# Where the last tile's residual lives, where six down-projection steps stand, and who stores the last tile, in a two-layer decoder trunk

## The diff under test

1. **Tile 15's residual lives in `xn`.** A list `res` gives `xr` for every tile but the last, and `xn` for tile 15; loads, output projection, squares, scaling and down projection use it. GpSimd loads it (`xy`) in slot 15 already, once the stores of tile 13, which leave from `xn`, have landed. Tile 14's final norm writes in place into `xr` and is stored from there, tile 15's in place into `xn`.
2. **Six `D` steps are held.** In slot 15 only 18 of tile 14's 24 `D` steps stand: 12 spread, 3 at the turn, 3 after the last `ds`. The last six (q = 3, 44 matmuls) stand in slot 16 behind the eight `y`, around the norm "F" of tile 15.
3. **Tile 14's final norm** no longer stands ahead of the `y`: its squares and sums, its split, its two matmuls with ones, Ln and Exp, and its scalings and stores are spread over the `F` steps of tile 15. The banks of the `F` steps of tile 15 change places by pairs, so that the held steps have banks 0 and 1.
4. **The last norm.** ScalarE runs an Ln on one column (`warm`) after the last square, ahead of its wait for the two matmuls. The wait on `normed` now stands ahead of that on the bank in every norm.
5. **The last stores.** Tile 15 is stored by SyncE's queue in eight DMAs of 256 KB, one for each chunk, and SyncE waits for them.

```diff
@@ slot_steps, slots 16 and 17
+    if s == NST + 1:
+        final("sa", "nd", "ns", "nh")
+        return out
     if not mixing:
-        final("sa", "nd", "ns", "nh")
-        if s == NST + 1:
-            return out
+        held = with_ends(p - 1, down_steps(p - 1))[-HELD:]
         y(*range(NC))
         end_y()
+        out += held[:2]
         nF("ns")
+        out += held[2:4]
         nF("nh", *range(NC))
+        out += held[4:]
+        F(4)
+        for c in range(NC):
+            out.append(("sq", "fin", p - 1, c))
+            out.append(("sa", "fin", p - 1, c))
+            F(1)
+        final("nd")
+        F(1)
+        final("ns")
+        F(1)
+        for st in final_scales(p - 1):
+            out.append(st)
+            if st[0] == "nh":
+                F(1)
         F(NCH)
         return out + with_ends(p, down_steps(p))
@@ slot_steps, slot 15
+    if not nxt:
+        out += load_y(s)
...
-    spread = len(down_steps(p)) - TURN - LAST
+    spread = len(down_steps(p)) - TURN - LAST - (held + 1 if held else 0)
...
-    D(LAST)
-    out += down + [("ao", s, 1)]
+    D(LAST if nxt else LAST + 1)
+    if nxt:
+        out += down
+    out.append(("ao", s, 1))
@@ psum_uses
-        return [((s, "g", ch), 2 * (ch % 2)), ((s, "u", ch), 2 * (ch % 2) + 1)]
+        b = 2 * ((ch + (s == NST - 1)) % 2)
+        return [((s, "g", ch), b), ((s, "u", ch), b + 1)]
@@ build_program
+        res = [xr] * (NST - 1) + [xn]
@@ ScalarE, norm_rstd
-                act.wait_ge(*u.full)
                 if n:
                     act.wait_ge(*normed.at(n - 1, 7))
+                if n == len(norm_no) - 1:
+                    act.wait_ge(*squared.at(n, 7))
+                    a(warm[:], col("eps"), AF.Ln)
+                act.wait_ge(*u.full)
@@ VectorE, scale
                 if kind == "fin":
-                    if s >= NST - 2 and c % 2 == 0:
-                        dve.wait_ge(stored[c // 2], 16 * s)
-                    stt(xn[:, c, :], xr[:, c, :], col("finn", c), rst[:], ALU.mult, ALU.mult).then_inc(normed.sem, 1)
+                    to = xr if s == NST - 2 else xn
+                    stt(to[:, c, :], res[s][:, c, :], col("finn", c), rst[:], ALU.mult, ALU.mult).then_inc(normed.sem, 1)
@@ GpSimd, load_residual
-                if s > NT:
+                if s == NST - 1:
+                    pool.wait_ge(stored[q], 16 * (s - 1))
+                elif s > NT:
                     pool.wait_ge(*normed.at(norm_no["fin", s - 1], 2 * q + 1))
...
-                pool.dma_start(out=xr[:, 2 * q:2 * q + 2, :], ...
+                pool.dma_start(out=res[s][:, 2 * q:2 * q + 2, :], ...
@@ SyncE
+            def store_last(c):
+                sp.wait_ge(*normed.at(norm_no["fin", NST - 1], c))
+                sp.dma_start(out=ov[1][NT - 1, :, c, :], in_=xn[:, c, :]).then_inc(last_stored, 16)
...
+            for c in range(NC):
+                store_last(c)
+            sp.wait_ge(last_stored, 16 * NC)
```

More of the change, by code:

```diff
@@ L39 @@
 LAST = 2
+HELD = 6
 def _col_layout():
@@ L92, in with_ends @@
                 out.append(("st", p, q))
-            else:
+            elif p != NST - 2:
                 out += [("sq", "fin", p, 2 * q), ("sq", "fin", p, 2 * q + 1)]
-        if st[0] == "D" and st[3:] == (1, 0) and p >= NT and st[2]:
+        if st[0] == "D" and st[3:] == (1, 0) and p >= NT and st[2] and p != NST - 2:
             out += [("sa", "fin", p, 2 * st[2] - 2), ("sa", "fin", p, 2 * st[2] - 1)]
@@ L104, in final_scales @@
         out += [("nh", "fin", p, 2 * q), ("nh", "fin", p, 2 * q + 1)]
-        if p + 1 < NST:
+        if p + 2 < NST:
             out.append(("xy", p + 1, q))
@@ L305, in slot_steps @@
     down = with_ends(p, down_steps(p))
+    held = 0 if nxt else HELD
     order = [(hp, kb) for hp in range(2) for kb in att_order(j)]
@@ L537, in build_program @@
         lbc = sb("lbc", [128, 8], F32)
+        warm = sb("warm", [128, 1], F32)
         NAR = 39584
@@ L619, in build_program @@
         stored = [semaphore("xr%d_stored" % i) for i in range(4)]
+        last_stored = semaphore("last_tile_stored")
         const_sp = semaphore("const_cols")
@@ L1051, in square @@
                     act.wait_ge(*(U[s, "y", c].empty if kind == "F" else U[s, "d", c // 2, c % 2].empty))
-                    src = xr
+                    src = res[s]
                 if c >= 2:
@@ L1301, in scale @@
                         dve.wait_ge(*U[s - 1, "Pu", 3].full)
-                src, dst = (xn, hTm) if kind == "m" else (xr, hTF)
+                src, dst = (xn, hTm) if kind == "m" else (res[s], hTF)
                 nm = ("mixn%d" if kind == "m" else "ffnn%d") % (s // NT)
@@ L1317, in down @@
                     dve.wait_ge(*u.full)
-                    tt(xr[:, 2 * q + c, :], u.ps, xr[:, 2 * q + c, :], ALU.add).then_inc(u.dsem, 1)
+                    tt(res[p][:, 2 * q + c, :], u.ps, res[p][:, 2 * q + c, :], ALU.add).then_inc(u.dsem, 1)
             def out_proj(s, c):
@@ L1323, in out_proj @@
                 dve.wait_ge(*u.full)
-                tt(xr[:, c, :], u.ps, xr[:, c, :], ALU.add).then_inc(u.dsem, 1)
+                tt(res[s][:, c, :], u.ps, res[s][:, c, :], ALU.add).then_inc(u.dsem, 1)
             def states(s, k):
@@ L1699, in load_residual @@
                     pool.wait_ge(stored[q], 16 * s)
-                pool.dma_start(out=xr[:, 2 * q:2 * q + 2, :], in_=xv[s // NT][s % NT, :, 2 * q:2 * q + 2, :]).then_inc(xr_in[q], 16)
+                pool.dma_start(out=res[s][:, 2 * q:2 * q + 2, :], in_=xv[s // NT][s % NT, :, 2 * q:2 * q + 2, :]).then_inc(xr_in[q], 16)
             def store(p, q):
@@ L1706, in store @@
                     pool.wait_ge(*normed.at(norm_no["fin", p], 2 * q + 1))
-                src = xr if p < NT else xn
+                src = xr if p < NT or p == NST - 2 else xn
                 pool.dma_start(out=ov[p // NT][p % NT, :, 2 * q:2 * q + 2, :], in_=src[:, 2 * q:2 * q + 2, :]).then_inc(stored[q], 16)
@@ L1732, in pool_program @@
                     load_residual(*st[1:])
-                elif what == "st":
+                elif what == "st" and st[1] < NST - 1:
                     store(*st[1:])
@@ L1745, in pool_program @@
             for q in range(4):
-                pool.wait_ge(stored[q], 16 * NST)
+                pool.wait_ge(stored[q], 16 * (NST - 1))
         def sp_program(sp):
```

## What the kernel has to compute

```python
for layer in range(2):
    h = rmsnorm(x, mix_norm[layer])
    if layer == 0:
        q, f_pre, i, g, u, v = jnp.split(h @ w_in_even, even_splits, axis=-1)
        a_out = hgrn2(q, f_pre, i, g, lower_bounds, gnorm)       # chunkwise gated recurrence
        b_out = spatial_gating(gelu(u), gelu(v), ...)            # 128-position chunks
        x = x + concat([a_out, b_out]) @ w_out_even
    else:
        h_glu, c_q, c_kv, k_rope = jnp.split(h @ w_in_odd, odd_splits, axis=-1)
        c_out = conformer_conv(h_glu, ...)                       # causal depthwise conv, width 31
        d_out = mla(c_q, c_kv, k_rope, positions, ...)           # causal attention, 4 heads
        x = x + concat([c_out, d_out]) @ w_out_odd
    h = rmsnorm(x, ffn_norm[layer])
    x = x + (silu(h @ w_gate) * (h @ w_up)) @ w_down             # inner width 2816
return rmsnorm(x, final_norm)
```

## Baseline

| | |
|---|---|
| three runs, slowest core | 3364.2, 3372.96 and 3380.24 us, median 3372.96 |
| profiled execution, slowest core | 3367.75 us |
| its span, core 2, first to last instruction | 3365.9 us |
| spans of the eight cores | 3335.0 to 3365.9 us |
| TensorE, VectorE, ScalarE, GpSimd busy | 92%, 50%, 39%, 5% of the span |
| TensorE's granted clock, mean | 0.973 of full speed |
| HBM traffic over the span | 202 GB/s |

### Its profile

The page is one execution under the profiler, slowest core; times in us unless marked ns, Lnnn a source line. Parts: engine busy times, 40 slices in busy tenths (PEclk is TensorE's granted clock), DMA queues, the critical chain, the costliest instruction groups (busy, mean ns, idle before and its releaser), DMA issues.

```text
span 3365.9 us, 49743 instructions; the slowest of 8 cores (3335.0 to 3365.9 us)
## 1 busy us (share of the span) xinstructions
PE 3082.5 (92%) x15833; PEld 1406.2 (42%) x15833; DVE 1678.5 (50%) x2608; ACT 1312.0 (39%) x1911; POOL 170.9 (5%) x289
## 2 busy tenths in 40 slices
PE   4598799999999999999999999999999999999987
PEld 1243344444444444444444443443444444444333
DVE  3663364535546363545344554636545355462632
ACT  3452352524444352524333434434434344443421
POOL 1111000000000000000000000000000000000000
PEclk9799899999999999999999999999999999999988
DMA  9689778797768677456465463652746547355243
GB/s 200 153 215 229 209 182 237 170 198 202 190 207 187 222 192 244 132 181 224 161 209 185 149 221 117 214 185 80 243 157 212 187 132 239 125 184 188 71 138 113
DMA packets 194983, 612.53 MB, mean 182 GB/s; under 512 B 38784, under 2 KB 55424, under 8 KB 189824
## 3 DMA queue, kind: packets, MB, share of 16 engines
q1 hardware_dynamic: 161712, 453.63, 43.1%
q0 software_dynamic: 33024, 155.73, 19.9%
HBM read 592.49 MB, written 88.34 MB: 202 GB/s over the span
## 4 chain that ended last, share of the span: by engine, by line
PE 61%; DVE 11%; DMA 9%; issue 8%; ACT 6%; SPq 3%; DVEq 1%; ACTq 0%; POOL 0%; POOLq 0%
PE ps L723 61%; DVE sb_arena L1261 4%; SPq L1772 3%; DMA wffnb<-sb_wF 2%; ACT sb_arena L1043 2%; DMA sb_wM<-wmixb 2%; ACT L1043 2%; DMA sb_wF<-wffnb 1%; DMA sb_wF<-wffn 1%; DVE sb_ssum L1261 1%; DVE sb_hTF L1269 1%; ACT sb_mixT L1043 1%; ACT sb_sq L1043 1%; DMA sb_arena<-sgu_wT 1%; DVE sb_arena L1269 1%
## 5 line engine op out<-in xcount | busy, mean ns | idle before, releaser
L723 PE MATMUL ps<-sb_hTF,sb_wF 128*128 128x512 bf16 x5632 | 1258.0, 381 | 56.6 <-DMA sb_wF<-wffnb 22.1
L723 PEld LDWEIGHTS ps<-sb_hTF,sb_wF 128*128 128x128 bf16 x5632 | 543.3, 98 | 727.9 <-issue 103.1
L723 PE MATMUL ps<-sb_act,sb_wF 128*128 128x512 bf16 x2816 | 642.6, 382 | 32.9 <-DVE sb_xr L1261 14.9
L1261 DVE TENSOR_TENSOR sb_act<-sb_gb,ps 128x512 bf16<-128x512 bf16 x352 | 240.2, 686 | 607.2 <-PE ps L723 397.8
L1043 ACT ACTIVATE sb_arena<-ps 128x512 bf16<-128x512 f32 (+4 forms) x584 | 389.2, 708 | 379.2 <-PE ps L723 322.6
L1261 DVE TENSOR_TENSOR sb_arena<-sb_arena 128x512 f32<-128x512 f32 (+10 forms) x462 | 381.5, 842 | 235.2 <-ACT sb_arena L1043 204.1
L723 PE MATMUL ps<-sb_hTm,sb_wM 128*128 128x512 bf16 x1920 | 433.8, 383 | 22.6 <-ACT sb_arena L1043 6.4
L723 PEld LDWEIGHTS ps<-sb_act,sb_wF 128*128 128x128 bf16 x2816 | 266.2, 98 | 369.6 <-issue 70.8
L1043 ACT ACT_TABLE_LOAD x165 | 211.7, 1283 | 481.6 <-PE ps L723 446.2
L1043 ACT ACTIVATE sb_gb<-ps 128x512 bf16<-128x512 f32 x352 | 205.2, 593 | 468.3 <-PE ps L723 460.9
L1261 DVE TENSOR_TENSOR sb_xr<-ps,sb_xr 128x512 f32<-128x512 f32 x256 | 172.6, 687 | 353.5 <-PE ps L723 333.9
(11 more groups left out here) (77 smaller groups left out, 1490.4 us busy)
## 6 DMA issues: line engine op xcount, KB each, us to landing
sb_wF<-wffnb SPq DMA_DIRECT2D x450, 512.0 KB, 4.5
sb_wM<-wmixb SPq DMA_DIRECT2D x280, 512.0 KB, 5.1
sb_wF<-wffnb SPq DMA_DIRECT2D x60, 384.0 KB, 3.6
sb_xn<-x POOLq DMA_DIRECT2D x16, 1024.0 KB, 16.7
sb_xr<-x POOLq DMA_DIRECT2D x32, 512.0 KB, 10.9
mid<-sb_xr POOLq DMA_DIRECT2D x32, 512.0 KB, 5.4
sb_xn<-mid POOLq DMA_DIRECT2D x16, 1024.0 KB, 12.5
sb_xr<-mid POOLq DMA_DIRECT2D x32, 512.0 KB, 8.9
```

The source lines that it names most:

```text
L723: return pe.matmul(out, lhsT=lhsT, rhs=rhs, start=st, stop=sp, skip_group_check=True)
L1261: return dve.tensor_tensor(out=out, in0=in0, in1=in1, op=op)
```

## Timing with the edit

The kernel needs nearly the same time, 0.46% less.

The ratio of the changed kernel's time to that of the kernel before is 0.9954, with a 95% interval of 0.9934 to 0.9973: a gain of 15.5 us on 3368, by the interval 9 to 22. In some executions the cores of one die ran at a lower clock; these are left out of this and of all ratios, and of e6, whose profiled execution is one of them, only the cores of the other die, 4 to 7, are read. Four executions of the changed kernel took 3344.0, 3346.0, 3354.9 and 3356.0 us; the forecast was 3352.0 and a gain of 21.0. The interval excludes that nothing changed, but the gain, 0.46%, is a little under the 0.5% from which the prediction called a kernel faster. The profiled execution took 3346.0 us, where that of before took 3367.75.

What follows compares the result with a forecast made beforehand. The prediction took TensorE's waits and slow stretches at the join of slots 15 and 16 as the bound. 21.8 - 0.4 - 1.5 - 1.2 + 1.3 + 1.0 = 21.0 us gained, from 3372.96 to 3352.0; range 3342 to 3363.

Steps and rivals of the forecast that it cites:

- the join: Where slots 15 and 16 meet: TensorE's waits and slow clock go, 38.9 us become 26.6, gain 21.8 us.
- the cost of nothing among the `F`: Tile 14's final norm and stores, spread over tile 15's `F`, stay hidden: cost 0.
- the 0.4 for the pair: Tile 14's two matmuls with ones now run among tile 15's `F`, costing 0.4 us.
- so the clock should just hold: Ahead of `y`(15): a gap of 2.05 us leaves the full clock, as one row's 2.20 us gap did.
- Attention: Tile 15's attention with fewer `D`: up to 1.7 us wait before the third scores; loss 1.5 us, bounds 0 and 5.
- Rival 1: Attention starves with `D` steps scarce and 8 us stay: gain 13 us, 3360; chance 0.10.
- The early load: Tile 15's residual load in slot 15 delays weights of `y`(14): cost 1.2 us, bounds 0 and 5.1.
- Rival 2: The residual's load collides with weights at `y`(14) and the next: 5.1 + 2 us, gain 15, 3358; chance 0.12.
- The last stores: Program's end: SyncE storing the last chunk alone gains 1.0 us, half issue, half smaller transfer; bounds -1 and +3.
- Rival 3: Program's end gives more: GpSimd's late part and 4 of 8 us behind the last landing go; gain 25, 3348; chance 0.08.
- `warm`: Last norm: the table load moves behind the last square, off the path: gain 1.3 us, bounds 0 and 1.3.
- Rival 4: Tile 14's stores slow the weight loads among the `F`: 8 us slower, 3381, or 3400; chance 0.04.

Runs made afterwards that it cites:

- e6: Changed kernel, tile 15's residual loaded only after tile 14's last `y`: first `y`(14) to first scores 119.0 us on cores 4 to 7, 124.8 in the changed kernel.
- e7: Changed kernel with e1's late load and `ao` ahead of tile 14's last two `D`: `y`(15) to first `F` 24.69 us, e1 26.38 on seven cores.
- e10: Changed kernel with three edits, the late load, `ao` ahead of two held `D`, first `D` ahead of the third scores: 3339.1 us, 0.9905 to the kernel before.
- e11: Changed kernel with e1's late load and the first `D` back ahead of the third scores: first scores to `y`(15) 72.52 us, e1 73.63.
- e1: Changed kernel, tile 15's residual loaded only after tile 14's last `F`: 3335.6 us, ratio to the kernel before 0.9903.
- e4: Changed kernel, SyncE storing the last tile, GpSimd waiting for these stores too: last pair with ones to the end 17.9 us, 10.8 in the changed kernel.
- e9: Kernel before with only SyncE's last stores, eight DMAs of 256 KB: last pair with ones to the end 12.05 us instead of 21.13.
- e2: Changed kernel, last tile stored by GpSimd again in four 512 KB DMAs, GpSimd waiting: last pair with ones to the end 19.9 us instead of 10.8.
- e3: Changed kernel, GpSimd issuing the last tile's four stores, SyncE waiting for them: last pair with ones to the end 17.1 us, 10.8 in the changed kernel.
- e8: Changed kernel without `warm`, the Ln on one column: last pair with ones to the end 12.06 us instead of 10.79.

## Review

### Why the prediction was right or wrong

**What bounds the kernel, and the join: right.** The gaps that were to go are gone, the held steps cover the norm "F", and the first `F` follows on them. From `y`(15) to the first `F` the prediction had 13.8 + 0.8 + 46 x 0.216 = 24.5 us; it is 24.69 where the clock holds (e7, e10). From the first `F` to the first `D` it is 76.4 us, the 352 matmuls and the pair, so the cost of nothing among the `F` and the 0.4 for the pair hold.

**The gap and the clock: the step "so the clock should just hold" failed.** The gap is 2.29 us and not 2.05, and on all eight cores the clock fell behind it: 1.7 us. The prediction argued from one row, a gap of 2.20 us with the full clock behind it, and had named a clock of 0.50 at the `y` as a sign of being wrong. In e11 the same 2.29 us were followed by either clock; one row without a drop could not carry the step.

**The base of the join.** The gain was read on core 2, the slowest, whose stretch from the first scores to the first `D` of tile 15 was 193.7 us, where the mean of the cores was 192.2. So 1.5 us of the 21.8 were that core's own. With 1.7 and 0.2 at the gap and 0.7 in the attention (below) this makes up 4.1 of the 4.7 us between -19.9 and -15.2; the rest is not accounted for.

**Attention: right in its mechanism.** The wait ahead of the third scores was put at up to 1.7 us and is 1.61, and the stretches of 18 matmuls starve nowhere. 84.4 us less 44 matmuls (9.5), less the shorter gap (5.28 from the last `D` to `y` before, 2.29 now) and with the 1.61 would be 73.5; five cores have 73.63. What was left out is the clock: on cores 0 to 2 it fell behind that wait too, for 1.5 to 1.6 us each. The term is 2.2 on the mean instead of 1.5. Rival 1 is wrong.

**The early load: mis-sized, 8.3 us instead of 1.2, and above its upper bound of 5.1.** The term came from slot 14's wait, where one load of 2 MB stands near the weights. In slot 15 the load comes on top of 4 MB that GpSimd has already there, loads of `xr` and stores of `xn` in turn, and it slows the 16 placements in SyncE's queue as well, behind which the next weights are issued. The wait for weights was 7.7 to 13.4 us on the eight cores, where it was 1.45 to 3.98 before. Rival 2 named this mechanism and priced it at 7 us against 1.2, near what e1 gives (7.4). In part that is luck: the 7 are the 5.1 of slot 14 and 2 for a second wait, where "as much again" would be 5.1, and what came was one wait, 7.3 us longer on the mean. Its argument against itself, that slot 14's load came too late to cause its wait, said nothing on a load that is issued as the first `y` begins.

**The last stores: mis-sized, 9.1 us instead of 1.0.** "Some 8 us ahead of the span's end, which I leave as it is" was the step. These us were GpSimd's `DRAIN`, 7.4 of them, and they left the path when GpSimd no longer came last. The upper bound of +3 allowed that GpSimd's part of the ending might be more than its issue, and gave it no size from a row. Rival 3 had this right in kind and too small, 4 of the 8. The issue and the smaller last transfer, the whole of the prediction's term, are worth 1.7 instead of 1.0; the 256 KB land in 2.1 us. The fit of the Trainium skill ("DMA: Bandwidth & Descriptors", Anatomy of one DMA), which is stated for DMAs that GpSimd issues, would make an estimate of 2.6; here SyncE issues them, and the measurement decides.

**`warm`: right,** 1.27 against 1.3. **Rival 4: wrong.** The stores of tile 14 leave among the `F`, and no `F` waits.

**The sum.** By the stretches the gain is 17.2 us, by the times 15.5 (9 to 22), and 21.0 was forecast. That these lie so near is luck: two errors of 7 and 8 us nearly cancel, and the 4.7 us at the join remain; neither the forecast's main line nor one rival describes what happened, which is rivals 2 and 3 together. Undone one at a time, by the stretches: without the early load the gain is 25.2 us (32 by the times), and without SyncE's stores it would be 17.2 - 9.1 = 8.1 us.

### What to carry to other kernels

A load that is moved earlier is paid for by whatever else is in the DMA engines then: look for the weights that TensorE will wait for next, and count what other queues already have standing, before it is called free. Read the end of a program by engine: the time from the last landing to the end of the span belongs to someone, and here giving the last work to another engine was worth 9.1 us, more than the 8.4 from the pair with ones to the last scaling. Look there also at the instructions that the kernel's text doesn't write. A clock that held once behind a gap is one case and no rule; where a step of work that is ready can be put into the gap, as in e7, both the wait and the question are gone.

### What the runs showed of the hardware that was not expected

- GpSimd's program ends with a `DRAIN` of 7.1 us (the change, e4, e9), 7.4 (before, e2) or 7.7 (e3), which begins behind its last instruction and is part of the span when GpSimd comes last. SyncE's took 0.007 us in the change, e3 and e4, and with SyncE last the span ends 0.3 us behind the landing.
- The granted clock fell to 0.50 behind the idle 2.29 us on all eight cores of the change, on seven in e1 and in e8, and on three in e11; behind 1.61 us it fell on three cores of the change, one of e1 and three of e7. Each fall cost 1.5 to 1.7 us. In e7 and e10, without the first of these gaps, and in e11 and e10, without the second, it fell there on no core. What else decides stays open. The window of core 4 of the change behind its 1.61 us, against that of core 1 above:

```profile
3107.81:3112.50 4.69, 4.69 (x27) 2.10 (x28) 3.65 (x8) 1.70 (x4) 0.00 (x0) 1.00 0.02 9
```

- 2 MB more on GpSimd's queue raised the landing of a 32 KB DMA of SyncE from 7.5 to 15.2 us and of a 512 KB one from 4.7 to 10.0 (8.8 and 6.8 in e1, without them).
